# State tiles turned back on VectorE instead of GpSimd, and the sums of an attention pair put ahead of the scans

**Trace summary.** One profiled execution on the slowest core, in us unless ns is written; L12 is line 12 of the kernel. 1 busy time (PEld: TensorE's weight loads), 2 busy tenths in 40 slices (PEclk: granted clock), 3 DMA queues, 4 the chain that ended last, 5 costly groups with the idle time before them and its releaser, 6 DMA issues. The chain is left out here.

```text
span 985.3 us, 15962 instructions
## 1 busy us (share of the span) xinstructions
PE 947.0 (96%) x5743; PEld 782.2 (79%) x5743; DVE 781.9 (79%) x1284; ACT 590.0 (60%) x949; POOL 339.9 (34%) x267
## 2 busy tenths in 40 slices
PE   6899998999999999999999999899999999999997
PEld 6789766776877888888889986677777788888885
DVE  5989998996666887788964689999857668787776
ACT  6435665857454666665654465765764456665654
POOL 0111665772330383246500147657506000101010
PEclk9999999999999999999999999999999999999999
DMA  8962423355454656555468433232644436555551
GB/s 230 241 212 89 163 93 109 107 128 172 133 170 155 199 185 200 183 192 192 132 166 262 141 118 128 87 118 97 187 149 154 151 129 214 180 196 180 196 186 43
DMA packets 135862, 156.79 MB, mean 159 GB/s; under 512 B 16400, under 2 KB 103032, under 8 KB 135800
## 3 DMA queue, kind: packets, MB, share of 16 engines
q1 hardware_dynamic: 135800, 155.98, 50.7%
HBM read 154.92 MB, written 1.05 MB: 158 GB/s over the span
## 5 line engine op out<-in xcount | busy, mean ns | idle before, releaser
L1576 DVE TENSOR_TENSOR wl<-ring,wh 128x1024 fp32r<-128x1024 f32 (+1 forms) x276 | 369.3, 1341 | 75.3 <-ACT wh L1278 73.9
L1278 ACT ACTIVATE wh<-ring 128x1024 fp32r<-128x1024 f32 (+1 forms) x276 | 288.7, 1048 | 142.2 <-PE pj L744 113.3
L744 PE MATMUL pj<-h,wh 128*128 128x512 f32 (+1 forms) x1344 | 295.5, 342 | 7.9 <-DVE wl L1576 6.0
L744 PE MATMUL pj<-wh,h 128*128 128x512 f32 (+1 forms) x832 | 276.0, 398 | 9.9 <-ACT gate L1265 6.3
L744 PEld LDWEIGHTS pj<-h,wh 128*128 128x128 f32 x1344 | 227.3, 190 | 36.6 <-issue 7.0
L744 PEld LDWEIGHTS pj<-wh,h 128*128 128x128 f32 x832 | 156.1, 189 | 56.4 <-issue 17.4
L744 PE MATMUL pj<-h,wl 128*128 128x256 f32 x1024 | 188.6, 282 | 0.0
L744 PEld LDWEIGHTS pj<-h,wl 128*128 128x128 f32 x1024 | 157.2, 191 | 6.9
L744 PE MATMUL pj<-wl,h 128*128 128x512 f32 (+1 forms) x416 | 160.9, 387 | 0.0
L2207 POOL TENSOR_TENSOR work<-work 128x512 f32<-128x512 f32 x20 | 41.0, 2048 | 286.9 <-DVE work L2025 191.6
L744 PEld LDWEIGHTS pj<-wl,h 128*128 128x128 f32 x416 | 79.0, 190 | 12.9
(11 more groups left out here) (313 smaller groups left out, 1415.9 us busy)
## 6 DMA issues: line engine op xcount, KB each, us to landing
ring<-in_ffn_w_up SPq DMA_DIRECT2D x44, 1024.0 KB, 5.1
ring<-in_w_in SPq DMA_DIRECT2D x40, 1024.0 KB, 5.1
ring<-in_ffn_w_down SPq DMA_DIRECT2D x22, 1024.0 KB, 4.9
ring<-in_w_in SPq DMA_DIRECT2D x16, 512.0 KB, 5.3
ring<-in_w_branch SPq DMA_DIRECT2D x8, 1024.0 KB, 5.1
ring<-in_w_out SPq DMA_DIRECT2D x8, 1024.0 KB, 5.1
ring<-in_w_branch SPq DMA_DIRECT2D x8, 512.0 KB, 5.9
ring<-in_w_in SPq DMA_DIRECT2D x8, 256.0 KB, 4.6
```

What stands on the lines that cost most here:

```text
L744: return nc.tensor.matmul(o, a, b, start=start, stop=stop, skip_group_check=True)
L1278: A(dst, src, ACT.Copy).then_inc(w_hi.sem, 1)
L1576: TT(dst, src, hi.bitcast(F32), ALU.subtract).then_inc(w_lo.sem, 1)
```

**Timings so far.**

| what | value |
|---|---|
| time, median of 3 runs | 986.3 us (985.3 to 986.48) |
| profiled execution | 987.02 us; its span 985.3 us |
| busy: TensorE | 947.0 us (96%) |
| busy: VectorE | 781.9 us (79%) |
| busy: ScalarE | 590.0 us (60%) |
| busy: GpSimd | 339.9 us (34%) |
| granted TensorE clock, mean | 0.995 of full |
| `wl` pieces on VectorE (line 1576), whole span | 276, mean 1341 ns |
| `s5_back` on GpSimd (line 2169), whole span | 64 multiplications, 1268 to 2290 ns each |

**Reference program.**

```python
def s5_mixer(u, ...):                      # 32 groups of 64 complex states, diagonal
    # h[t] = a * h[t-1] + x[t], along the 256 tokens
    _, _, h_re, h_im = lax.associative_scan(combine, (a_re_b, a_im_b, x_re, x_im), axis=1)
    y = (jnp.einsum('gip,bsgp->bsgi', c_re, h_re)
         - jnp.einsum('gip,bsgp->bsgi', c_im, h_im) + d_skip * ug)
    y = jax.nn.gelu(y.reshape(bsz, seq, SSM_WIDTH))
    return y * jax.nn.sigmoid(y @ w_glu)

def nsa_mixer(q, k_all, v_all, gates, ...):   # 8 heads; compressed, selected, sliding window
    ...
    p = e / jnp.maximum(jnp.sum(e, axis=-1, keepdims=True), 1e-30)
    return g[..., 0:1] * o_cmp + g[..., 1:2] * o_slc + g[..., 2:3] * o_win

x = x + jnp.sum(gate * y, axis=2) @ w_out     # then: x = x + conv_ffn(rms_norm(x))
```

**Change tried.**

`s5_back` is moved from GpSimd's program into VectorE's and called right behind `s5_scan` of the same state tile. `nsa_sum` is moved from the start of slot s + 2 to slot s + 1, behind the weight split and `nsa_max` and ahead of `s5_scan`. Semaphores and tiles are the same; GpSimd keeps its `s5_turn`.

```diff
@@ VectorE
+                def s5_back(s):
+
+                    v.wait_ge(g5_ready.sem, g5_ready.at(l, s + 1))
+                    gs = s5xs[s % 2].rearrange("p c (b t) -> p (c b) t", b=2)
+                    for c in range(2):
+                        ins = TT(halves(s5as[s % 6][:, c, :]), gs, tab[:, c, s:s + 1, :].broadcast_to([P, 4, P]), ALU.mult)
+                    ins.then_inc(h5_ready.sem, h5_ready.up())
...
-                    if q in NSA_R:
-                        nsa_sum(NSA_R[q])
...
                     if q in NSA_S:
                         nsa_max(NSA_S[q])
+                    if q in NSA_X:
+                        nsa_sum(NSA_X[q])
                     if q in S5_G:
                         s5_scan(S5_G[q])
+                        s5_back(S5_G[q])
@@ GpSimd
-                def s5_back(s):
-
-                    g.wait_ge(g5_ready.sem, g5_ready.at(l, s + 1))
-                    gs = s5xs[s % 2].rearrange("p c (b t) -> p (c b) t", b=2)
-                    for c in range(2):
-                        ins = TT(s5as[s % 6][:, c, :].rearrange("p (m t) -> p m t", m=4), gs,
-                                 tab[:, c, s:s + 1, :].broadcast_to([P, 4, P]), ALU.mult)
-                    ins.then_inc(h5_ready.sem, h5_ready.up())
...
-                    if q in S5_G:
-                        s5_back(S5_G[q])
```

**Effect.** Slower: a run takes 0.72% more time than it did.

The changed kernel takes 993.24 us (median of 4 runs) against 986.39 us: ratio 1.0072, 95% interval 1.006 to 1.0085. It is slower by about 7 us. The profiled execution took 993.09 us and its span is 991.4 us; the mean granted clock of TensorE is 0.991 of full, against 0.995 before.

The account below looks back on a forecast made before the run. TensorE was taken to set the pace. Closing one stall per layer with its clock loss gives 2 x (2.5 + 1.75) = 8.5 us at most; 7 us were taken as won: 979.3 us, range 974.5 to 985.5.

Parts of the forecast that it names:

- Low parts: From 95 to 210 us TensorE never waited for a low part of the weights; no time was set against it.
- VectorE's load: VectorE, each layer: multiplications add 17.9 us, most of 8.7 and 6.8 us slowdown goes, leaving 2 to 5 us more.
- The early sum: Sum ahead of scan: reciprocal 3 to 4 us earlier, closing a 2.5 us TensorE stall in each layer.
- The clock: TensorE's granted clock, 0.93 over 25 us around each layer's large stall: 1.75 us lost, returned when the stall closes.
- The rival that was named: VectorE's slowdown stays, 17.9 us a layer are added, low parts come 6 us late, less 4 won: 990 us; slower 0.13.

**Why the prediction was wrong.**

The forecast was 979.3 us, faster; measured were 993.24 us against 986.39, ratio 1.0072.

**The main cause.** Once per layer TensorE waits for one bank of PSUM (the memory that it writes its results to), which holds the outputs of the first S5 group, until VectorE has copied it out. The copy stands behind everything of the slot before. With the change that slot holds a wait for the exponentials (1.01 us), the sum and reciprocal (0.30 us), the scan and the new multiplications (1.21 us), and the copy starts 2.7 us later. TensorE stands for 3.4 us in place of 1.2, and its clock falls to half (granted 0.50 from 136 to 140 us; a three-multiplication step takes 1.28 us in place of 0.69, until about 141 us). The layer is 2.74 us late when that stall ends, 2.16 us of it by the longer stall, and 2.74 us late at its end; with layer 1 it makes 6.1 us of span. With this copy alone moved ahead of the sum, the changed kernel took 987.2 us, 1.001 of the kernel before, and its profiled run kept the full clock in both layers' mixers. The same move in the kernel before gave 1.0005, so it is no gain of its own.

**"Low parts" were taken for the only thing that TensorE gets from VectorE in time.** This is the step that failed. The forecast said that TensorE never waited for a low part in this stretch and so gave VectorE's lateness no price in its sum. The trace before already had the other link: a stall of 1.20 us in front of the attention values, 133.24 us, which the profile names only "issue". The end of VectorE's copy (132.69 + 0.45 us) lies right in front of them. A wait of known length and place was left out of the sum; the change made 3.36 us of it in layer 0 and 3.37 us in layer 1.

**VectorE's load was forecast rightly in kind.** GpSimd's multiplications did slow it: once they had left, the first scans of odd tiles fell from 1093 to 431 ns, and the low parts from 1603 to 1395. VectorE's busy time even fell by 3.2 us, where 2 to 5 us more per layer had been forecast. The Trainium skill, in "SBUF — State Buffer", section "Who interferes with whom", says that a VectorE instruction with two SBUF inputs contends with a GpSimd instruction that reads SBUF; by that rule, the trace agrees: both inputs of these scans lie in SBUF, and the multiplications that take one input from PSUM stayed at 0.68 us with and without GpSimd's. But the relief and the new work fell on different slots. First scans of even tiles were little slowed (518 ns before, 434 after), and the slot ahead of the bank's copy holds an even tile. There the scan became 0.45 us shorter and the low part 0.56 us, 1.0 us in all, against 1.2 us of multiplications, 0.3 us of sum and reciprocal and a wait of 1.0 us. The average balanced; this slot did not.

**The early sum.** It was forecast to close both 2.5 us stalls, in which TensorE waits for a late gate copy of ScalarE, and return their clock, 7 of 8.5 us. Alone it won 3.2 us (983.6 us, ratio 0.9965). The step is the right one but mis-sized: the 2.5 us stalls went, but one of 1.2 us in each layer came up at a later gate copy, the sum lengthened the bank's stall from 1.2 to 1.9 us, and in layer 1 the clock fell to half behind that.

**The clock.** Its loss was taken to vanish. It doubled: 0.86 over 25 us after, 0.93 before, which is 3.5 against 1.75 us in each layer, though a part of the 3.5 falls into the stall itself. The Trainium skill, in "TensorE: Matmul & The Clock Gate", section "What's actually happening", has the gate switch between half and full rate by how busy TensorE was; by that rule, the trace agrees in kind: in the mixers of these runs the half rate shows only behind stalls of 1.91 us and longer, though not behind each of them.

**The rival that was named** had 990 us, near in time but not in cause: it let the slowdown of VectorE stay and the low parts come late. The slowdown went from the scans and by about half from the low parts. One low part did come late, by 1.4 us in each layer.

**What stays open.** The multiplications alone on VectorE cost 3.4 us (990.2 us, ratio 1.0036). In the profiled run TensorE waited about 2 us longer in each layer (6.2 against 4.2 us in layer 0), with a gate stall of 2.9 us that did not shrink and a new one of 1.6 us. The shift from odd to even slots would explain it, but no run tried that by itself. How the loss parts between the stall and the half clock behind it is not measured by itself either, as no run has the 3.4 us stall at full clock.

**What to carry to other kernels.**

Before loading an engine, list everything that it hands to the bottleneck engine and what stands ahead of each item in its program, not only the kind of wait that shows most; a short stall that the profile leaves unnamed is such an item. A balance over a stage is no balance in each slot: compare the added and the saved time in the slots with a hand-over. Two edits that cost little apart (ratios 0.9965 and 1.0036) can stack in front of one hand-over and cost more (1.0072). An instruction that frees a bank then belongs ahead of work that may wait: worth 6 us in the changed kernel, nothing in the kernel before.

**What the runs showed of the hardware.**

The clock did not fall behind every stall of a given length. In the kernel before it was at half behind 2.51 us; with the multiplications alone moved, the profiled run had a stall of 2.87 us at 159.89 us, and the three multiplications behind it took 0.68 us, full rate:

```profile
159.89 0.47 PE L744 MATMUL pj<-wh,h 128*128 128x512 f32 x1 [2.87 <-ACT gate L1265]
160.20 0.39 PE L744 MATMUL pj<-wl,h 128*128 128x512 f32 x1
160.42 0.61 PE L744 MATMUL pj<-wh,h 128*128 128x512 f32 x2
160.88 0.39 PE L744 MATMUL pj<-wl,h 128*128 128x512 f32 x1
161.10 0.61 PE L744 MATMUL pj<-wh,h 128*128 128x512 f32 x2
```

With the sum alone moved ahead, one profiled run had both outcomes behind a stall of the same length. In layer 0 two multiplications behind it took 0.63 us, full rate, and in layer 1 1.05 us, half:

```profile
133.58 0.44 PE L744 MATMUL pj<-pcT,vc 128*64 128x128 f32 x4 [1.92 <-issue]
...
134.96 0.63 PE L744 MATMUL pj<-wh,h 128*128 128x512 f32 x2
```

```profile
612.62 0.44 PE L744 MATMUL pj<-pcT,vc 128*64 128x128 f32 x4 [1.91 <-issue]
...
614.14 1.05 PE L744 MATMUL pj<-wh,h 128*128 128x512 f32 x2
```

The runs with the multiplications alone moved spread over 3.6 us (987.0 to 990.6) as their mean clock went from 0.998 down to 0.994; 0.004 of 988 us is 4.0 us, so the clock is about enough for the spread (an estimate). And a short VectorE scan could lose far more than its own length to a GpSimd neighbour: in the kernel before two first scans, from 151.37 us, took 2.88 us beside the GpSimd multiplications of the first row below; in the changed kernel, without these, two took 0.73 us (second row):

```profile
150.41 3.54 POOL L2169 TENSOR_TENSOR s5a<-s5x,tab 128x512 f32<-128x512 f32 x2 [4.61 <-DVE s5x L1905]
```

```profile
136.93 0.73 DVE L1905 TENSOR_TENSOR_SCAN bnat<-s5p,bnat 128x128 f32<-128x128 f32 x2
```
